# Two of five final row tiles get their input row added on TensorE

**Profiler page.** How to read it: one execution, slowest core, us unless ns; L and a number is a source line. 1 busy time by engine, 2 the same in 40 slices (tenths; PEclk the granted TensorE clock), 3 DMA queues, 4 the chain that set the end, 5 groups by cost and what they waited for, 6 DMA issues and landing times.

```text
span 573.5 us, 8744 instructions
## 1 busy us (share of the span) xinstructions
PE 534.7 (93%) x3220; PEld 296.8 (52%) x3220; DVE 269.6 (47%) x813; ACT 163.4 (28%) x440; POOL 100.0 (17%) x133
## 2 busy tenths in 40 slices
PE   3999999989999999999999999994899999999982
PEld 2877774547787876444555555554233333333320
DVE  2332565777676754434455565354453222221127
ACT  5411344433232321223454343211211121111213
POOL 4000002423232412100000000101113222221113
PEclk9999999999999999999999998995899999999997
DMA  9924014004002100580654020556499999999464
GB/s 302 377 65 148 0 42 180 1 1 147 0 2 79 69 2 1 172 327 26 212 184 174 1 111 37 206 222 215 130 365 358 404 381 363 377 377 325 102 188 170
DMA packets 38319, 98.10 MB, mean 171 GB/s; under 512 B 8703, under 2 KB 10930, under 8 KB 38246
## 3 DMA queue, kind: packets, MB, share of 16 engines
q1 hardware_dynamic: 30392, 78.25, 37.5%
q0 software_dynamic: 3984, 11.48, 7.6%
q10 hardware_dynamic: 3902, 7.82, 3.6%
HBM read 84.99 MB, written 16.55 MB: 177 GB/s over the span
## 4 chain that ended last, share of the span: by engine, by line
PE 89%; issue 4%; DMA 2%; DVE 2%; ACT 2%; POOL 0%; SPq 0%; DVEq 0%; POOLq 0%; ACTq 0%
PE bank L1005 15%; PE bank L605 11%; PE bank L897 10%; PE bank L498 8%; PE bank L1028 8%; PE bank L620 5%; PE bank L591 5%; PE bank L694 3%; PE bank L513 3%; PE bank L842 2%; PE bank L861 2%; PE bank L825 2%; PE bank L987 2%; PE bank L504 1%; DMA expert_x<-h_rows,router_index 1%
## 5 line engine op out<-in xcount | busy, mean ns | idle before, releaser
L1005 PE MATMUL bank<-gate_up,expert_xT 128*32 128x512 f32 x384 | 78.9, 598 | 0.0
L1005 PE MATMUL bank<-weight_ring,expert_xT 128*32 128x512 f32 x384 | 72.0, 598 | 0.0
L605 PE MATMUL bank<-hT,weight_ring 128*128 128x288 f32 x256 | 70.5, 412 | 0.0
L897 PE MATMUL bank<-weight_ring,mixT 128*128 128x512 f32 x128 | 61.7, 617 | 0.0
L605 PEld LDWEIGHTS bank<-hT,weight_ring 128*128 128x128 f32 x256 | 46.9, 190 | 12.0 <-issue 1.5
L1299 POOL TENSOR_TENSOR small<-small 128x1 f32<-128x1 f32 (+5 forms) x25 | 19.7, 790 | 184.8 <-DVE small L1862 184.8
L498 PE MATMUL bank<-hT,weight_ring 128*128 128x288 f32 x192 | 47.3, 407 | 0.6 <-ACT gla_v L1482 0.6
L1028 PE MATMUL bank<-down,expert_hiddenT 128*32 128x512 f32 x312 | 45.5, 612 | 1.4 <-ACT expert_hiddenT L1783 1.4
L498 PEld LDWEIGHTS bank<-hT,weight_ring 128*128 128x128 f32 x192 | 36.2, 190 | 10.9 <-issue 1.1
L897 PEld LDWEIGHTS bank<-weight_ring,mixT 128*128 128x128 f32 x128 | 23.0, 194 | 22.3 <-issue 21.8
L1005 PEld LDWEIGHTS bank<-weight_ring,expert_xT 128*32 128x32 f32 x384 | 18.4, 110 | 29.6 <-issue 29.4
(11 more groups left out here) (356 smaller groups left out, 851.8 us busy)
## 6 DMA issues: line engine op xcount, KB each, us to landing
down<-in_exp_w_down SPq DMA_DIRECT2D x13, 1024.0 KB, 20.4
weight_ring<-in_w_in SPq DMA_DIRECT2D x5, 2048.0 KB, 8.5
gate_up<-in_exp_w_gate SPq DMA_DIRECT2D x16, 512.0 KB, 12.2
gate_up<-in_exp_w_up SPq DMA_DIRECT2D x16, 512.0 KB, 14.1
weight_ring<-in_exp_w_gate SPq DMA_DIRECT2D x16, 512.0 KB, 7.9
weight_ring<-in_exp_w_up SPq DMA_DIRECT2D x16, 512.0 KB, 12.1
weight_ring<-in_w_out SPq DMA_DIRECT2D x2, 2048.0 KB, 8.0
down_ring<-in_exp_w_down SPq DMA_DIRECT2D x3, 1024.0 KB, 21.4
```

The lines of the kernel that those rows point to most:

```text
L605: last = mm(o[:, 0:HALF], w[:, k, j * P:(j + 1) * P], hT[:, k, half], start=(k == 0), stop=(k == KD - 1))
L897: last = mm(bank[3][0:ROWS[i], 0:512], mixT[:, k, T0[i]:T0[i] + ROWS[i]], ring(G_WO0 + hf, 512)[:, k, :], start=(k == 0), stop=(k == KD - 1))
L1005: last = mm(o[t, :], xgT[:, q % 2, k, t], w[:, k], start=(k == 0), stop=(k == KD - 1))
```

**Old kernel.**

| | before |
|---|---|
| median of three runs | 574.13 us |
| the profiled execution: its own time | 575.27 us |
| its span, first to last instruction | 573.5 us |
| PE (TensorE, matmul) busy | 534.7 us, 93% |
| DVE (VectorE) busy | 269.6 us, 47% |
| ACT (ScalarE) busy | 163.4 us, 28% |
| POOL (GpSimd) busy | 100.0 us, 17% |
| mean granted TensorE clock | 0.976 |

**Task.**

```python
def rms_norm(x, w):
    xf = x.astype(F32)
    y = xf * lax.rsqrt(jnp.mean(xf * xf, axis=-1, keepdims=True) + EPS) * w.astype(F32)
    return y.astype(x.dtype)
...
    xp = xp + hier_moe(rms_norm(xp, norm2_w[i]), *moe_w)
...
y_prompt = rms_norm(xp, final_norm_w)
y_sample = rms_norm(xs, final_norm_w)
```

**Patch.** For tiles 2 and 3, TensorE first multiplies the row `x_out(i)` by the unit matrix into the bank and adds the product with the one-hot matrix onto it. VectorE no longer adds there. ScalarE squares the two banks, one half at a time, with a sum for each; VectorE adds the two sums and later scales from the banks into `x_out(i)`. The tiles 0, 1 and 4 go as before. A branch for overfull experts (`fullest > CAP`) replaces its chain of waits by counts on the semaphore `slots`.

```diff
+        BY_PE = (2, 3)
...
                         o = fill(("end", i, hf), (2 * i + hf) % 8)
-                        done(mm(o[:, :], last_hot[:, i, :], half, start=True, stop=True), ("end", i, hf))
+                        if i in BY_PE:
+                            pe.wait_ge(S(f"x{i}_in"), 48 if i < 2 else 32)
+                            mm(o[:, :], ident[:, :], x_out(i)[:, hf * 512:(hf + 1) * 512], start=True, stop=False)
+                        done(mm(o[:, :], last_hot[:, i, :], half, start=i not in BY_PE, stop=True), ("end", i, hf))
...
+                if i in BY_PE:
+                    act.wait_ge(S("final_sq"), i)
+                    for hf, at in ((0, A_SSQ2 + i), (1, A_SSQ + i)):
+                        o = full(act, ("end", i, hf))
+                        ins = a(mixT[0:r, hf, 0:512], o[:, :], ACT.Square, accum_out=small[0:r, at:at + 1])
+                    ins.then_inc(S("final_sq"), 1)
+                    continue
...
             for i in range(NT + 1):
-                if i + 1 < NT:
+                if i + 1 < NT and i + 1 not in BY_PE:
                     end_rows(i + 1)
                 if i < NT:
                     dve.wait_ge(S("final_sq"), i + 1)
+                    if i in BY_PE:
+                        link(v.tensor_tensor(col(A_SSQ + i), col(A_SSQ + i), col(A_SSQ2 + i), ALU.add))
                     mean(A_SSQ + i, A_MS + i, 1, ROWS[i], D, "final_mean")
                 if i >= 1:
                     n = i - 1
                     dve.wait_ge(S("final_rms"), n + 1)
+                    if n in BY_PE:
+                        for hf in range(2):
+                            f = slice(hf * 512, (hf + 1) * 512)
+                            o = full(dve, ("end", n, hf))
+                            ins = v.scalar_tensor_tensor(out=x_out(n)[:, f], in0=o[:, :], scalar=col(A_RS + n, 1, ROWS[n]),
+                                                         in1=wfb[0:ROWS[n], f], op0=ALU.mult, op1=ALU.mult)
+                        ins.then_inc(S("y_normed"), 1)
+                        continue
```

More of the change, by code:

```diff
@@ L248, in encoder_layer @@
         A_EBL = 192
-        A_TILE, A_LAST, A_ID = 208, 216, 224
+        A_TILE, A_LAST, A_ID, A_SSQ2 = 208, 216, 224, 232
+        BY_PE = (2, 3)
         NQ = NG + 1
@@ L1407, in _ @@
             with pool.If(fullest > CAP):
-                pool.wait_ge(S("slots"), 1)
+                pool.wait_ge(S("slots"), 6)
                 pool.wait_ge(S("map_empty"), 16)
@@ L2474, in _ @@
                 v.tensor_copy(weights[:, :, 1:2], VW2)
[L2475 to L2478, removed]
+                v.tensor_tensor(R("SLOT"), R("POS"), ebase[:, :].unsqueeze(1).broadcast_to([P, NT, NE]), ALU.add).then_inc(S("slots"), 1)
+                dve.wait_ge(S("slots"), 1)
+                for n, (name, x) in enumerate((("A1", "X1"), ("A2", "X2"))):
+                    v.tensor_tensor(R("TMP"), R(name), R("SLOT"), ALU.mult).then_inc(S("slots"), 1)
+                    dve.wait_ge(S("slots"), 2 * n + 2)
+                    v.tensor_reduce(R(x), R("TMP"), AX.X, ALU.add).then_inc(S("slots"), 1)
+                    dve.wait_ge(S("slots"), 2 * n + 3)
                 for k, x in ((0, "X1"), (1, "X2")):
```

**Effect.** Run time stayed within half a per cent, up by 0.33%.

The changed kernel takes 575.46 us (median of 20 runs) beside 573.56 us for the kernel before (20 runs). The ratio is 1.0033, with a 95% interval of 1.0022 to 1.0043: about 1.9 us slower, 1.3 to 2.5 us. One of the 20 runs of the kernel before took 1890 us; the ratio compares fast runs alone and leaves it out.

The account below looks back on a forecast made before the run. VectorE was taken to set the end, but to wait for tile 4's product behind TensorE's four added products, ending 2.6 us later despite its relief: 574.1 + 2.6 = 576.7 us, range 574.6 to 578.2.

Parts of the forecast that it names:

- its 2.6 us: End of the last scaling: about 572.8 instead of 570.2 us, 2.6 us later, with the store tail unchanged.
- four added products: TensorE, ahead of tile 4's product: eight more instructions at 0.44 us add 3.5 us, so it ends at about 566.5 us.
- VectorE would idle nearly 2 us: VectorE before tile 4's addition, which stands ahead of three scalings: idle nearly 2 us, addition beginning at about 566.7 us.
- everything behind that addition: VectorE from tile 4's addition on: addition 1.4, columns 0.4, scaling from banks 1.45, two scalings with columns 2.8 us.
- VectorE's relief: VectorE, four half-tile additions fewer (2.7 us), less split scalings and column additions: some 2.2 us gained if it alone counted.
- The path to the other side: Added products overlap TensorE's existing waits, tile 4 is ready for VectorE: about 571.9 us; chance of a faster kernel 0.08.
- ScalarE's squares from banks: ScalarE, squares for tiles 2 and 3: about 0.7 us a half, done before VectorE's last work, costing nothing.

**Why the prediction was right.**

The main cause of the slowdown is TensorE's extra work ahead of its last product. With only the four products with the unit matrix left out of the changed kernel, it took 572.24 us instead of 575.46 (ratio to the kernel before 0.9974 instead of 1.0033), and the stage from the first product to the last scaling 14.45 us instead of 17.93. These 3.48 us turn a small gain, 0.83 us of the stage's 15.28, into a loss. The mechanism of the prediction is the one that the runs show; that its 2.6 us met the stage's 2.65 so closely is in part luck, since two wrong sizes cancel.

- The prediction held that TensorE executes in order, so that four added products delay the last one, that of tile 4, by 3.5 us. With the products alone put into the kernel before it was 3.44 us. In the changed kernel it was 4.06 us: the products cost 3.48 us, and the remaining 0.58 us come with a wait that the prediction had left out. TensorE stands idle for 0.38 us until the row of tile 2 has landed from HBM. With the products left out and this wait kept, tile 4's product still started 7.61 us into the stage, instead of 7.03 in the kernel before. The Trainium skill, "PSUM — Partial Sum Buffer", section "Engine vs sequencer instructions", says that matmuls start and complete in program order; the trace agrees, tile 4's product starting directly after the last product of tile 3, at 565.55 us.
- It held that VectorE would idle nearly 2 us before tile 4's addition, and that this addition would begin at about 566.7 us, 11.8 us after the first product. The trace has 2.26 us and 12.29 us. That it shows the addition at 566.75 us all the same is luck: the stage began 0.43 us earlier than in the kernel before.
- It held that everything behind that addition would follow unchanged, to an end of the last scaling 6.1 us later. It took 5.64 us. Every term came out shorter: the addition 1.30 us for 1.4, the columns 0.37 for 0.4, the scaling from banks 1.39 for 1.45, and the last two scalings 2.58 for 2.8. In the kernel before, the last two scalings (2.47 us) stood behind a wait of 0.34 us for GpSimd, and the changed kernel has no such wait. The shorter end (0.46 us) and the uncounted wait for the row (0.58 us) nearly cancel: the stage grew by 2.65 us, where 2.6 had been forecast.
- The measured difference of the medians is smaller, 1.9 us with an interval of 1.3 to 2.5, and the stage of the one profiled execution lies just above it. Two things may make up the rest; neither is shown. The wait for the row need not occur in every execution: with the products alone in the kernel before, the first of them started 3.51 us into the stage without a wait. Without the 0.58 us the stage would have grown by about 2.1 us (an estimate). And executions of one kernel differ in TensorE's mean granted clock over the whole program: of the 20 runs of the changed kernel, those with the higher one are mostly the shorter ones (577.33 us at 0.977, 574.76 us at 0.987). The forecast of 576.7 us lies 1.2 us above the measured 575.46; about half of that is the kernel before, taken at 574.13 us from three runs and measured at 573.56 from twenty.
- VectorE's relief, put at 2.2 us if it alone counted, is too large. With the products left out, the stage was only 0.83 us shorter than before. Four additions less (2.74 us), two scalings in halves (0.13 us more each, put at 0.1) and two column additions (0.19 us each, put at 0.2) leave 2.1 us; but 1.2 us of this goes to a wait for ScalarE's squares of tile 1, a time that the addition of tile 2 used to fill. The path to the other side, on which the products cost nothing and 571.9 us come out, was therefore weaker than priced, by the stage. The medians do not settle its size: the kernel without the products, which adds no rows to the tiles 2 and 3, took 572.24 us beside 573.88 for the kernel before, 1.6 us less (0.7 to 2.4).
- That ScalarE's squares from banks cost nothing at the end held: they took 0.60 us a half, where 0.7 had been put down, and in the kernel without the products VectorE shows no wait for them. With tile 4 taken third it does: there VectorE waits 1.89 us for the squares of tile 3.

The place of the products matters as much as their number. With the same instructions on every engine and tile 4 taken third instead of last, the kernel took 574.15 us, level with the kernel before (ratio 1.0003, 0.9991 to 1.0015).

**What to carry to other kernels.**

In this kernel, moving work from the engine that sets the end to another engine did not pay, because the other engine's new work stood, in its own order, ahead of something the first one waits for: follow the last tile through both queues before adding up busy times. Work taken out of an in-order queue may have filled a wait; subtract the wait that appears in its place (here 1.2 of 2.1 us). When work must be added, try the items that need none of it first in the order (here the stage became 2.31 us shorter).

**What the runs showed of the hardware.**

The time of GpSimd's small operation on one column went with what VectorE was doing. Where a scaling that reads both its tensors from SBUF was under way when it began, it took 1.52 us (the POOL row at 563.38 us of the changed kernel); where the scaling reads one of them from a bank, it took 0.55 us (568.47 us). The kernels without the products and with tile 4 third show 0.55 us beside a bank-reading scaling too. What began first also counted. In the kernel before, this row holds the operations for the tiles 3 and 4:

```profile
566.14 2.04 POOL L1299 TENSOR_TENSOR small<-small 128x1 f32<-128x1 f32 x2 [1.03 <-DVE small L1862]
```

The second of the two took 0.54 us. It began at about 567.6 us, just ahead of a scaling that reads both tensors from SBUF (567.70 us), and was not held. For tile 3, the reading of the banks came with a GpSimd step about 1 us shorter, and VectorE's wait of 0.34 us for it was gone, which the prediction had not counted.

The Trainium skill, "GPSIMD Engine Reference", section "1. Specifications", says that GpSimd shares its SBUF interfaces with VectorE and meets contention with VectorE instructions that have two SBUF inputs; the two durations of 1.52 and 0.55 us agree with that. No run here changed the operands of the scaling alone, so the cause is not shown by itself.
